# Differential attention: which of GpSimd, VectorE and ScalarE does the squares, the addition of the two maps and the outputs' copies

**Profiler page.** One profiled execution on the slowest core, in us unless ns is written; L12 is line 12 of the kernel. 1 busy time (PEld: TensorE's weight loads), 2 busy tenths in 40 slices (PEclk: granted clock), 3 DMA queues, 4 the chain that ended last, 5 costly groups with the idle time before them and its releaser, 6 DMA issues.

```text
span 2082.3 us, 32485 instructions
## 1 busy us (share of the span) xinstructions
PE 2024.0 (97%) x12969; PEld 1766.2 (85%) x12969; DVE 1377.4 (66%) x1936; ACT 940.4 (45%) x1420; POOL 88.9 (4%) x121
## 2 busy tenths in 40 slices
PE   6999999999999999999999999999999999999999
PEld 4998898998899987569988886688888888878997
DVE  3768798768976776657766756866555335855454
ACT  4344535334643445663355446842222323655342
POOL 1000000000100000310001000010000001100000
PEclk8999999999999999999999999999999999999999
DMA  9897877888877885647954321035344231425553
GB/s 348 277 316 281 297 260 263 302 271 313 273 257 268 303 292 188 226 148 264 303 180 152 113 90 41 12 111 174 130 139 164 81 112 61 142 81 198 180 177 113
DMA packets 240469, 411.32 MB, mean 198 GB/s; under 512 B 10236, under 2 KB 179669, under 8 KB 240341
## 3 DMA queue, kind: packets, MB, share of 16 engines
q1 hardware_dynamic: 239744, 409.31, 57.2%
q10 hardware_dynamic: 597, 0.23, 0.0%
HBM read 408.47 MB, written 1.05 MB: 197 GB/s over the span
## 4 chain that ended last, share of the span: by engine, by line
PE 79%; DVE 12%; ACT 4%; DMA 2%; issue 2%; SPq 0%; POOL 0%; DVEq 0%; ACTq 0%
PE bank L2305 21%; PE bank L2202 14%; PE bank L2204 13%; PE bank L2203 13%; DVE w_lo L1424 3%; PE bank L2395 2%; PE bank L2397 2%; PE bank L2396 2%; DVE gate_b L1480 2%; DMA xs<-in_ada_w 1%; DVE mid L1586 1%; PE bank L2154 1%; PE bank L2566 1%; ACT w_hi L890 1%; DVE astat L1898 1%
## 5 line engine op out<-in xcount | busy, mean ns | idle before, releaser
L1424 DVE TENSOR_TENSOR w_lo<-stage,w_hi 128x2048 fp32r<-128x2048 f32 x255 | 582.1, 2290 | 405.4 <-ACT w_hi L890 405.3
L890 ACT CAST w_hi<-stage 128x2048 fp32r<-128x2048 f32 x255 | 485.7, 1906 | 639.9 <-PE bank L2305 208.9
L2202 PE MATMUL bank<-h_hi,w_hi 128*128 128x256 f32 (+1 forms) x2336 | 699.3, 299 | 0.8 <-DVE w_lo L1424 0.8
L2203 PE MATMUL bank<-h_lo,w_hi 128*128 128x256 f32 (+1 forms) x2336 | 696.3, 298 | 0.0
L2204 PE MATMUL bank<-h_hi,w_lo 128*128 128x256 f32 (+1 forms) x2336 | 696.3, 298 | 0.0
L2202 PEld LDWEIGHTS bank<-h_hi,w_hi 128*128 128x128 f32 x2336 | 447.8, 192 | 14.3 <-DVE w_lo L1424 1.1
L2204 PEld LDWEIGHTS bank<-h_hi,w_lo 128*128 128x128 f32 x2336 | 447.7, 192 | 12.5
L2203 PEld LDWEIGHTS bank<-h_lo,w_hi 128*128 128x128 f32 x2336 | 447.8, 192 | 12.3
L2305 PE MATMUL bank<-w_hi,h_hi 128*128 128x512 f32 x776 | 244.0, 392 | 2.1 <-DVE mid L2066 1.2
L2305 PE MATMUL bank<-w_lo,h_hi 128*128 128x512 f32 x776 | 242.6, 390 | 0.0
L2305 PE MATMUL bank<-w_hi,h_lo 128*128 128x512 f32 x776 | 242.5, 390 | 0.0
(11 more groups left out here) (275 smaller groups left out, 2100.5 us busy)
## 6 DMA issues: line engine op xcount, KB each, us to landing
ada<-in_ada_w SPq DMA_DIRECT2D x114, 1024.0 KB, 5.5
stage<-in_ffn_w_in SPq DMA_DIRECT2D x88, 1024.0 KB, 9.1
stage<-in_ffn_w_out SPq DMA_DIRECT2D x44, 1024.0 KB, 5.1
stage<-in_ffn_w_gu SPq DMA_DIRECT2D x44, 1024.0 KB, 5.2
stage<-in_ffn_w_down SPq DMA_DIRECT2D x22, 1024.0 KB, 4.9
stage<-in_a_w_in SPq DMA_DIRECT2D x12, 1024.0 KB, 7.5
stage<-in_diff_w_in SPq DMA_DIRECT2D x12, 1024.0 KB, 5.4
ada<-in_kv_ada_w SPq DMA_DIRECT2D x8, 1024.0 KB, 7.4
```

The costliest lines, as they stand in the source:

```text
L890: a.copy(w_hi[:, s, :], stage[:, s, :]).then_inc(hi_done, 1)
L1424: v.tensor_tensor(w_lo[:, s, :], stage[:, s, :], w_hi[:, s, :].bitcast(F32), ALU.subtract).then_inc(lo_done, 1)
L2202: m.matmul(dst[:, 0:T], wh, h_hi[:, h0:h0 + T], start=(k == ks[0]), stop=False)
L2203: m.matmul(dst[:, 0:T], wh, h_lo[:, h0:h0 + T], start=False, stop=False)
```

**Timings so far.**

| what | value |
|---|---|
| time, median of 3 runs | 2082.36 us (2082.19 to 2086.64) |
| span of the profiled execution | 2082.3 us |
| PE busy | 2024.0 us, 97% |
| VectorE (DVE) busy | 1377.4 us, 66% |
| ScalarE (ACT) busy | 940.4 us, 45% |
| GpSimd (POOL) busy | 88.9 us, 4% |
| chain that ended last | PE 79%, DVE 12%, ACT 4%, DMA 2%, issue 2% |

**Reference program.**

```python
# from diff_attention; keys and values are context and latent tokens, one after the other
lam = (jnp.exp(jnp.sum(lq1 * lk1)) - jnp.exp(jnp.sum(lq2 * lk2)) + lambda_init)

def attend(qb, keys, vals):
    s = jnp.einsum('bhmtd,bhmsd->bhmts', pair(qb), keys).astype(f32) * DIFF_DH ** -0.5
    p = jax.nn.softmax(s, axis=-1)
    a = (p[:, :, 0] - lam * p[:, :, 1]).astype(vals.dtype)
    return jnp.einsum('bhts,bhse->bhte', a, vals)

def finish(o):
    o = rmsnorm(o, subln) * (1.0 - lambda_init)      # over the 128 values of a head
    return o.transpose(0, 2, 1, 3).reshape(Bt, Lt, DIFF_HEADS * 2 * DIFF_DH) @ w_out
```

**Patch.** GpSimd gets a program for this stage, `diff_pool`. For each job it adds the two maps, after VectorE has scaled the second one by the coefficient in place (before, VectorE did both in one fused instruction). For heads 0 to 6 it also squares the head's output and adds the halves of the squares twice, from 128 to 32 values for each token and head, so that VectorE's sum reads a quarter of them. The copies of the outputs of heads 0 to 6 out of PSUM move from ScalarE to VectorE. Head 7 keeps its copy and its square on ScalarE. TensorE's transposes wait for GpSimd in place of VectorE, and the first value product of a head waits for VectorE's copy in place of ScalarE's.

```diff
--- before.py
+++ after.py
@@ -860,6 +860,25 @@
                     cf = n_stat(J, 4).unsqueeze(2).broadcast_to([P, R, nk])
                     t.done(g.tensor_tensor(pr, pr, cf, ALU.mult), pool_s, (tag, "scaled", J))
 
+            def diff_pool(tag, w):
+
+                for J in range(len(diff_jobs) + 2):
+                    if J < len(diff_jobs):
+                        p0, p1 = (x[:, 0:(4 - diff_jobs[J][2]) * P] for x in probs_d[(J + 2) % 4])
+                        pool.wait_ge(dve_s, t.at((tag, "p1", J)))
+                        t.done(g.tensor_tensor(p0, p0, p1, ALU.add), pool_s, (tag, "p", J))
+                    if J >= 9 and J % 4 == 1:
+                        h = (J - 9) // 4
+                        sq = silu_t[:, h % 2, :]
+                        pool.wait_ge(dve_s, t.at((tag, "evO", h)))
+                        if h >= 2:
+                            pool.wait_ge(dve_s, t.at((tag, "osum", h - 2)))
+                        t.done(g.tensor_tensor(sq, w.qT[:, h, :], w.qT[:, h, :], ALU.mult), pool_s, (tag, "osq512", h))
+                        sq = sq.rearrange("p (t d) -> p t d", t=4)
+                        for n in (64, 32):
+                            pool.wait_ge(pool_s, t.at((tag, f"osq{8 * n}", h)))
+                            t.done(g.tensor_tensor(sq[:, :, 0:n], sq[:, :, 0:n], sq[:, :, n:2 * n], ALU.add), pool_s, (tag, "osq" if n == 32 else "osq256", h))
+
             for s in subs:
                 if s["T"] == 256:
                     for tt in range(2):
@@ -871,6 +890,8 @@
                             lo_pair(s, k, c)
                 if s["kind"] == "nsa":
                     nsa_pool(f"s{s['n']}")
+                elif s["kind"] == "diff":
+                    diff_pool(f"s{s['n']}", Wide(s))
 
 
         @block.scalar
@@ -1304,11 +1325,12 @@
                     if 0 <= J - 4 and jobs[J - 4][1] == 3:
 
                         h = jobs[J - 4][0]
+                        if h < 7:
+                            continue
                         act.wait_ge(pe_s, t.at((tag, "pv", J - 4)))
                         t.done(a.copy(w.qT[:, h, :], bank[6 + h % 2][:, :]), act_s, (tag, "evO", h))
                         act.wait_ge(act_s, t.at((tag, "evO", h)))
-                        if h >= 2:
-                            act.wait_ge(dve_s, t.at((tag, "osum", h - 2)))
+                        act.wait_ge(dve_s, t.at((tag, "osum", h - 2)))
                         t.done(a.activation(silu_t[:, h % 2, :], w.qT[:, h, :], ACT.Square), act_s, (tag, "osq", h))
                 for h in range(8):
                     if h == 1:
@@ -1886,31 +1908,36 @@
             def diff_dve(s, tag, w):
                 jobs = diff_jobs
                 def osum(h):
-                    dve.wait_ge(act_s, t.at((tag, "osq", h)))
-                    t.done(v.reduce_sum(ada_row[:, 4 * h:4 * h + 4], silu_t[:, h % 2, :].rearrange("p (t d) -> p t d", t=4), AX_X), dve_s, (tag, "osum", h))
+                    n = P if h == 7 else P // 4
+                    dve.wait_ge(act_s if h == 7 else pool_s, t.at((tag, "osq", h)))
+                    t.done(v.reduce_sum(ada_row[:, 4 * h:4 * h + 4], silu_t[:, h % 2, :].rearrange("p (t d) -> p t d", t=4)[:, :, 0:n], AX_X), dve_s, (tag, "osum", h))
                 for J in range(len(jobs) + 1):
                     if J < len(jobs):
                         h, tt, k0 = jobs[J]
                         b, nk = J % 2, (4 - k0) * P
                         dve.wait_ge(pe_s, t.at((tag, "s", J)))
                         if J >= 4:
-                            dve.wait_ge(dve_s, t.at((tag, "p", J - 4)))
+                            dve.wait_ge(dve_s, t.at((tag, "p1", J - 4)))
                         t.done(v.reduce_max(d_max(J), bank_all[:, d_bank(J):d_bank(J) + 2, 0:nk], AX_X, negate=True), dve_s, (tag, "neg", J))
                     if J == len(jobs):
                         gate(s, tag, 0)
                     if 0 <= J - 1:
                         i = J - 1
-                        nk = (4 - jobs[i][2]) * P
-                        p0, p1 = probs_d[(i + 2) % 4][0][:, 0:nk], probs_d[(i + 2) % 4][1][:, 0:nk]
+                        p1 = probs_d[(i + 2) % 4][1][:, 0:(4 - jobs[i][2]) * P]
                         dve.wait_ge(act_s, t.at((tag, "exp", i)))
                         t.done(v.reciprocal(d_inv(i), d_den(i, 1)), dve_s, (tag, "inv", i))
                         dve.wait_ge(dve_s, t.at((tag, "inv", i)))
                         t.done(v.scalar_tensor_tensor(out=d_coef(i), in0=d_inv(i), scalar=NEG_LAM, in1=d_den(i, 0), op0=ALU.mult, op1=ALU.mult), dve_s, (tag, "coef", i))
                         dve.wait_ge(dve_s, t.at((tag, "coef", i)))
-                        t.done(v.scalar_tensor_tensor(out=p0, in0=p1, scalar=d_coef(i), in1=p0, op0=ALU.mult, op1=ALU.add), dve_s, (tag, "p", i))
+                        t.done(v.tensor_scalar(p1, p1, d_coef(i), None, ALU.mult), dve_s, (tag, "p1", i))
                     if J >= 8 and J % 4 == 0:
-                        osum((J - 8) // 4)
+                        h = (J - 8) // 4
+                        dve.wait_ge(pe_s, t.at((tag, "pv", 4 * h + 3)))
+                        t.done(v.tensor_copy(w.qT[:, h, :], bank[6 + h % 2][:, :]), dve_s, (tag, "evO", h))
+                    if J >= 11 and J % 4 == 3:
+                        osum((J - 11) // 4)
                 gate(s, tag, 1)
+                osum(6)
 
                 def means(a0, a1):
                     d0 = ada_row[:, 128 + 2 * a0:128 + 2 * a1].rearrange("p (j m) -> p j m", m=2)[:, :, 0]
@@ -2649,7 +2676,7 @@
                         i = J - lag
                         h, tt, k0 = jobs[i]
                         src, dst = (probs_d[(i + 2) % 4][0], bank[4 + i % 2]) if w.diff else (probs_g[i % 2], bank[2 + i % 2])
-                        pe.wait_ge(dve_s, t.at((tag, "p", i)))
+                        pe.wait_ge(pool_s if w.diff else dve_s, t.at((tag, "p", i)))
                         if i >= 2:
                             pe.wait_ge(act_s, t.at((tag, "evT", i - 2)))
                         for kt in range(4 - k0):
@@ -2662,7 +2689,7 @@
                         i = J - lag - 1
                         h, tt, k0 = jobs[i]
                         if h >= 2 and tt == 0:
-                            pe.wait_ge(act_s, t.at((tag, "evO", h - 2)))
+                            pe.wait_ge(dve_s if w.diff else act_s, t.at((tag, "evO", h - 2)))
                         pe.wait_ge(act_s, t.at((tag, "evT", i)))
                         for kt in range(4 - k0):
                             fl = dict(start=(kt == 0), stop=(kt == 3 - k0))
```

**Effect.** The kernel now needs 1.0% more time.

The change made the kernel slower. In the first comparison it took 2106.31 us (median of 4, 2105.41 to 2109.8) against 2084.5 us: a ratio of 1.0101, 95% interval 1.0089 to 1.0113. Timed again in a later series it took 2101.08 us (6 runs) against 2089.29 us (15 runs): 1.0068, 1.0042 to 1.0093. The prediction was 2083.0 us.

The account below looks back on a forecast made before the run. The prediction took TensorE to bound the attention loop (8.05 of 8.18 us a head). With 0 to 0.3 us lost or won per head and a tail about even, it summed to +0.6 us, 2083.0 us, range 2080.5 to 2088.0.

Parts of the forecast that it names:

- TensorE's bound on the gain: Attention loop: TensorE busy 8.05 of 8.18 us a head, so at most about 0.13 us a head, 1 us in all.
- GpSimd's load: GpSimd's additions and squares in the attention loop: 5.5 to 6.7 us a head, fitting into 8.18.
- Delay of the first job's map: Map's path to TensorE's transposes: 0.27 us off, 1.04 to 1.36 on, against 1.06 slack; 0.3 us early to just late.
- 0 to 0.3 us lost or won per head: Attention loop: expected effect on each head, drawn from when the first 512-column job's map reaches TensorE.
- The strongest rival named: GpSimd half as slow again beside VectorE's SBUF traffic: up to 10 us a head, 2092 us; any slower end 0.18.
- The tail: Stage's tail: ScalarE's release saves TensorE about 1 us; the seventh head's late squares cost the normalisation about as much.

**Why the prediction was wrong.**

The forecast was no change, 2083.0 us with 2080.5 to 2088.0 as the range; the kernel took 2106.3 us, and 2101.1 us when timed again (1.0068, 1.0042 to 1.0093).

Three words for what follows: the loop is the attention loop up to its last score matmuls, where heads follow one another, each of four jobs; the tail is from there to the first matmul of the output projection; the stage is both.

**Main cause.** In the attention loop a head went from 8.17 to 10.30 us because VectorE, which runs its program in order, stood waiting for GpSimd in two ways. At the sum of a head's squares it stood 1.22 us until GpSimd had added the halves, and at instructions that cannot run beside GpSimd's it stood about 1.5 us more: the scaling of the third job took 1.09 us in place of 0.35, and two coefficients 0.50 and 0.66 in place of 0.22. Together 2.7 us. The rest of VectorE's head is 7.3 us of work and 0.35 of short gaps, and with the 2.7 that fills the 10.3: VectorE sets the pace, where TensorE did before. The next job's row maxima came late by that, then ScalarE's exponentials, then TensorE's scores, whose matmuls stood 1.85 us a head for the exponentials. Moving VectorE's sum alone two jobs later took the loss in the loop from 10.8 to 5.4 us. Moving GpSimd's squares behind the third job's addition as well took it to 1.35, with GpSimd's work per head unchanged at 6.1 us. With the additions alone on GpSimd it was 0.4, and the whole kernel took 1.0007 (0.9993 to 1.0020) of the time before.

**TensorE's bound on the gain: right.** The forecast that no more than 1 us could be won, since TensorE is busy 8.05 us of 8.18 in a head, was never contradicted: the kernel with the additions alone on GpSimd, the fastest of the variants, took 8.22 us a head.

**GpSimd's load: right.** It was put at 5.5 to 6.7 us a head and measured 6.11 (the rows named, 1040 to 1359 ns for 512 columns and 740 for 256, with half of that for 128, add up to 5.7 to 6.7). An addition of 512 columns took 1263 to 1302 ns over all 16, inside the 1040 to 1359 expected.

**Delay of the first job's map: right, and it was the wrong path.** The forecast followed the map from VectorE over GpSimd to TensorE for the first job of a head and found 0 to 0.3 us. With the additions alone on GpSimd, which lengthen just this path, the whole loop lost 0.4 us.

**"0 to 0.3 us lost or won per head": the step that failed.** It measured 2.13 us a head. The forecast took GpSimd's 2.2 us of squares as filling its idle time and asked only whether maps reach TensorE in time. It never walked through VectorE's new program, where a sum stands two jobs ahead of where its input is sure to be done, in front of row maxima that everything else needs. The engine that had been 95% full (7.79 of 8.18 us) was given a wait, while its work was being taken away.

**The strongest rival named: near the loop's time by luck, with the wrong mechanism.** It said that GpSimd would slow down by half beside VectorE's SBUF traffic, up to 10 us a head and some 10 us in all. A head did take 10.3 us and the loop lost 10.8, but GpSimd's instructions kept their times (the additions of 512 columns 1263 to 1302 ns, those of 256 columns 722 to 731, the squares in the loop 1038 to 1043) and VectorE's grew: the kernel with the squares alone on GpSimd took 8.93 us a head, 0.76 above before, and the coefficient and the combining instruction beside the square took 0.48 and 0.28 us longer than their likes. The one-column coefficients waited for GpSimd's instruction to its end: in the kernel after, the one that began at 1297.41, under an addition that ran until 1298.05, ended at 1298.07. The scaling of 256 columns ended 0.15 us behind the square that it ran beside. The Trainium skill, on the page "SBUF — State Buffer", section "Who interferes with whom", describes an exclusive lock on a port pair that VectorE shares with GpSimd, held for a whole instruction and wanted by VectorE's instructions with two SBUF inputs and by `tensor_scalar` in its two-port modes, never by `tensor_reduce`. The traces agree: the held ones were the coefficients (two inputs, 0.50 and 0.66 us for 0.22), the combining instruction (two inputs, 1.03 for 0.75) and the scaling (1.09 for 0.35), while the row maxima took 682 to 1225 ns after the change and 682 to 1226 before. The row maxima read PSUM, so they are a weak test of the rule on reductions.

**The tail: sign wrong.** The forecast set TensorE's gain of 1 us from a free ScalarE against the late squares of the seventh head and took them as even. The tail lost 3.4 us. By the timelines TensorE's matmuls stood there 1.20 us for ScalarE's copy in the kernel before; that wait is gone, and in the kernel after they stood 1.46 us for GpSimd's addition of the last head's third job, late behind the squares of the sixth head, and 1.81 us for another copy. ScalarE has the square root of the normalisation in its program ahead of that copy; the root waits for the sums of the squares of seven heads, the last of them late, and TensorE's last value product waits for the copy. A shorter wait of 0.78 us for the addition ahead of these is there with the additions alone too, and that tail lost nothing. First the wait in the kernel before:

```profile
1333.83 1.16 PE L2670 MATMUL bank<-mid 128*128 128x128 f32 x8 [1.20 <-ACT mid L1295]
```

Then the kernel after:

```profile
1352.63 0.44 PE L2683 MATMUL bank<-ident,mid 128*128 128x128 f32 x2 [1.46 <-POOL mid L869]
...
1354.87 1.25 POOL L880 TENSOR_TENSOR silu_t<-silu_t 128x256 f32<-128x256 f32 x2
...
1356.16 0.29 DVE L1913 TENSOR_REDUCE ada_row<-silu_t 128x4 f32<-128x128 f32 x1 [2.57 <-POOL silu_t L880]
...
1356.87 0.23 ACT L1309 ACTIVATE ada_row<-ada_row 128x28 f32<-128x28 f32 x1 [3.39 <-DVE ada_row L1947]
1357.01 0.35 ACT L1316 COPY mid<-bank 128x256 f32<-128x256 f32 x1
...
1357.41 0.71 PE L2697 MATMUL bank<-mid 128*128 128x128 f32 x4 [1.81 <-ACT mid L1316]
```

It is again an engine's order that turns a late side result into a wait of everything. The four kernels with the squares on GpSimd (the changed one, the squares alone, VectorE's sum alone moved, and GpSimd's squares moved with it) lost 2.1 to 4.9 us there, the most where the squares came latest, and the one without them nothing. No run changes ScalarE's order, so this is read from the traces.

**What was lost ahead of the loop.** In the first trace 7.0 of the 21 us were lost ahead of the loop, where the two kernels do the same. The granted clock from 800 to 1000 us was 0.91 in it and 0.96 in the trace of before; in a second trace of the changed kernel it was 0.95 and 0.8 us were lost. So most of the 7.0 is not there every time. The kernel before lost nothing there in two traces, though 30 timed runs of it spread from 2083.1 to 2093.0 us. The loop and its tail account for 14.2 us, 0.7%, and that is what the second timing shows (1.0068).

**Open.** How the 4.0 us that went with the new order on GpSimd (5.4 to 1.35) divide between the third job's addition standing behind the squares and VectorE's scaling meeting the square was not separated by a run: the new order does away with both. The traces say that the time was VectorE's: with its sum alone moved it stood 1.84 us a head beside GpSimd (0.74 at the scaling, 1.10 at three coefficients), with the new order as well 0.97, and a head went from 9.22 to 8.42. TensorE's own wait for the late addition was 0.20 us a head. What remains open is whether the clock ahead of the loop has anything to do with the change: the six traces of changed kernels lost 0.8 to 7.2 us there, the two of the kernel before at most 0.2, and the clock was lower over the whole execution in the first four runs of the changed kernel (0.985 to 0.986) than in most of its later six (0.986 to 0.991).

**What to carry to other kernels.**

When work moves to an idle engine, walk through the program of every engine that will wait for it, above all of the fullest one, and ask at each wait what stands behind it: a result that nobody needs for 10 us becomes urgent if its consumer stands in front of something urgent. Put the consumer as late as its buffers allow, and in the receiving engine's queue put the side work behind the job that the others wait for. Price GpSimd's work beside VectorE with a wait of VectorE's two-input and scaling instructions for what is left of GpSimd's current one, and count it only where VectorE has no slack: with the additions alone on GpSimd, VectorE's coefficient took up to 659 ns in place of 220, and the loop of some 60 us lost 0.4.

**What the runs showed of the hardware that was not expected.**

- A wait of VectorE beside GpSimd does not scale with its own work: a coefficient of one column took 0.22 us alone, up to 0.66 us beside an addition of 512 columns and 0.70 beside a square. Row maxima and the copy of a head's output, which read PSUM, were not held up; the copy took 682 to 684 ns each time.
- On GpSimd a product of a tile with itself was cheaper than the sum of two tiles: 1.04 against 1.27 us for 512 columns. Whether the product or the single tile makes the difference was not separated.
- Waits of TensorE were followed by a lower clock in one of two traces of the same kernel. In the second trace of the changed kernel TensorE had stood idle several times in the tail of the stage, 1.8 us the longest, and then its matmuls ran at the lower level (1.2 GHz) for some 7 us, so that the granted clock from 1340 to 1361 us was 0.84; in the first it stayed at 1.00 from 1347 to 1367 over the same work. The stage took 88.0 us in place of 87.0. The window of the second trace, TensorE alone:

```profile
1340.00:1361.00 21.00, 15.30 (x97) 0.84 0.00 1
```
